# Block turns on VectorE and 32-row value products in the prompt attention of a two-layer decoder step

## The diff under test

- The turns by TensorE are gone. VectorE turns the probabilities in SBUF, one instruction for two heads of a step, in 32x32 blocks: each block is turned in place, so keys of block j stand on the 32 partitions of the query block n they belong to.
- So a value product takes 32 keys of one query block: weights of 32 rows by 64 columns, 128 moving columns, for each key block j, query block n and head e. Where j and n differ, the values have to stand on other partitions: VTK is copied three times, shifted by 32, 64 and 96 partitions (`turn_values`, six DMAs).
- Products are made once for both jp: the order of the steps has jp inside br, and only steps with jp = 1 have products, two by two halves ahead of the next scores. Their sums take all four M banks, one for each n, for two query tiles at a time; outputs are drained once for a group of eight steps. The compressed branch is turned by VectorE and multiplied the same way.
- PB is split in two buffers of different width, PT has one for each query tile; ScalarE and VectorE have no drains of turns any more.
- Four of the eight query rotations go from VectorE to GpSimd (`rope_rest`), between its first steps.
- The shifted copies lie where other things were: some loads of the samples' cache and the second slot of the output weights (`load_out1(sp, 1)`) come after the last product, as does GpSimd's split of the first slot; the samples wait for all prompt outputs.

```diff
-        STEPS = [(gp, i, jp, br) for gp in range(2) for two in ((3, 0), (2, 1)) for jp in range(2) for br in range(2)
+        STEPS = [(gp, i, jp, br) for gp in range(2) for two in ((3, 0), (2, 1)) for br in range(2) for jp in range(2)
                  for i in two]
...
             sp.wait_ge(s_done.sem, 4 * 32)
             for n in range(1, NS):
                 cache(1, n, 1)
+            sp.wait_ge(pv_done.sem, PV_ALL)
+            for n in range(4, NS):
+                cache(1, n, 0)
+            load_out1(sp, 1)
...
+        def turn_values(sp):
...
+            for r in range(1, SUBS):
+                c = 32 * r
+                sp.dma_start(VT[r][0:P - c, :, :, :], VTK[c:P, :, :, :]).then_inc(d_vt, 16)
+                sp.dma_start(VT[r][P - c:P, :, :, :], VTK[0:c, :, :, :]).then_inc(d_vt, 16)
...
             for hu in range(10):
                 scale_probs(pool, hu)
+                if hu in (1, 3, 5, 7):
+                    rope_rest(pool, 4 + hu // 2)
...
+            pool.wait_ge(pv_done.sem, PV_ALL)
             split_lo(S0["out1"], S0["out1"] % 2)
...
+        def rope_rest(pool, m):
+
+            dst, far = P0[:, QR[m], :], SW[:, m % 2, :]
+            pool.wait_ge(d_swq[m % 2], 64 * (m // 2 + 1))
+            rope_g.on(pool.tensor_tensor(far, far, SIN, ALU.mult))
+            rope_g.on(pool.tensor_tensor(dst, P0[:, m, :], COS, ALU.mult))
+            pool.wait_ge(rope_g.sem, rope_g.now)
+            rope_g.on(pool.tensor_tensor(dst, dst, far, ALU.add))
+            pool.wait_ge(rope_g.sem, rope_g.now)
+            rope_p.on(pool.tensor_scalar(dst, dst, SCALE, None, ALU.mult))
...
-                    for x, (jj, e) in enumerate(HEADS):
-                        pe.wait_ge(p_ready.sem, 4 * hu + x + 1)
-                        y = 2 * e + jj
-                        mm = pe.transpose(bank[:, y * P:(y + 1) * P], PB[:, hu % 2, x, kt * P:(kt + 1) * P], IDENT)
...
+            def cmp_values(g):
...
+                for n in range(SUBS):
                     for e in range(2):
-                        r = slice(e * HD, (e + 1) * HD)
-                        c = gp * P + e * HD
-                        mm = pe.matmul(M[r, 2 + hu % 2, jp * 256:(jp + 1) * 256], VTK[:, kt, br, c:c + HD],
-                                       pt_slot(q)[:, e * 256:(e + 1) * 256], start=False, stop=LAST[hu] and kt == i)
-                    pv_done.on(mm)
+                        mm = pe.matmul(M[e * HD:(e + 1) * HD, n, 0:2 * P], CVK[rows32(n), gp, e * HD:(e + 1) * HD],
+                                       TC[gp][rows32(n), two, :, :].rearrange("p i (j e) c -> p e i j c", e=2)[:, e],
+                                       start=True, stop=False)
+                pv_done.on(mm)
+
+            def values(hu, tiles, last):
+                gp, i, _, br = STEPS[hu]
+                pe.wait_ge(p_turned.sem, 2 * hu + 2)
+                for kt in tiles:
+                    for j in range(SUBS):
+                        for n in range(j if kt == i else 0, SUBS):
+                            v = VT[(j - n) % SUBS]
+                            for e in range(2):
+                                c, k = gp * P + e * HD, kt * P + 32 * j
+                                mm = pe.matmul(M[e * HD:(e + 1) * HD, n, (i > 1) * P:(i > 1) * P + P], v[rows32(n), kt, br, c:c + HD],
+                                               PT[i][rows32(n), :, e, k:k + 32], start=False,
+                                               stop=hu % 8 == 7 and kt == i and j == n)
+                if last:
                     pv_done.on(mm)
...
+                    values(hu - 1, kts[0:len(kts) // 2], False)
+                if hu + 2 < len(STEPS):
+                    scores(hu + 2, 0)
+                if kts:
+                    values(hu - 1, kts[len(kts) // 2:], True)
+                if hu + 2 < len(STEPS):
+                    scores(hu + 2, 1)
...
             ss_done.on(mm)
+            pe.wait_ge(o_out.sem, len(PAIRS))
...
+            def turn(hu, jj):
+
+                _, i, jp, _ = STEPS[hu]
+                if jj == 0 and pv_before(hu):
+                    dve.wait_ge(pv_done.sem, pv_before(hu))
+                dve.wait_ge(p_ready.sem, 4 * hu + 2 * jj + 2)
+                p_turned.on(dve.transpose(PT[i][:, 2 * jp + jj, :, :], pb(hu)[:, 2 * jj:2 * jj + 2, 0:(i + 1) * P]))
...
+                turn(hu, 0)
+                if hu + 1 < len(STEPS):
+                    norm(hu + 1, 0)
+                turn(hu, 1)
+                if hu + 2 < len(STEPS):
+                    row_max(hu + 2, 0)
+                if hu + 1 < len(STEPS):
+                    norm(hu + 1, 1)
+                if hu + 2 < len(STEPS):
+                    row_max(hu + 2, 1)
...
             def exps(hu, jj):
                 o, n = 4 * (hu % 2), (STEPS[hu][1] + 1) * P
-                if hu >= 2 and jj == 0:
-                    act.wait_ge(q_fill.sem, q_step[hu - 2] + STEPS[hu - 2][1] + 1)
+                if hu >= 2:
+                    act.wait_ge(p_turned.sem, 2 * (hu - 2) + jj + 1)
```

More of the change, by code:

```diff
@@ L280, in program @@
         WC = [WC0, at("WC1", [P, 16, P], F32, wh_at + S0["out1"] % 2 * SLOT * 4)]
-        (PB, PT, PTB), e = packed(h_at, ("PB", [P, 2, 4, SEQ], F32), ("PT", [P, 4, 512], F32), ("PTB", [P, 4, 512], F32))
-        assert e <= g_at
+        (PBA, PBB), pt_at = packed(h_at, ("PBA", [P, 4, SEQ], F32), ("PBB", [P, 4, 2 * P], F32))
+        assert pt_at + 20480 <= g_at
+        PT = {3: at("PT3", [P, 4, 2, 4 * P], F32, pt_at), 0: at("PT0", [P, 4, 2, P], F32, pt_at + 16384),
+              2: at("PT2", [P, 4, 2, 3 * P], F32, pt_at), 1: at("PT1", [P, 4, 2, 2 * P], F32, pt_at + 12288)}
         QR = (14, 15, 18, 19, 8, 9, 10, 11)
@@ L290, in program @@
             tmp_at, ("CA", [P, N_CA], F32), ("CBF", [P, 3 * P], BF16), ("GT", [P, QT, 48], F32),
-            ("CVT", [P, NCOL], F32), ("CKT", [P, NCOL], F32), ("CVK", [2 * NC, 2, P], F32))
+            ("CVT", [P, NCOL], F32), ("CKT", [P, NCOL], F32), ("CVK", [P, 2, P], F32))
         assert e <= tmp_end, (e, tmp_end)
@@ L327, in program @@
         SECOND_KV = slots("CC_", [s_at + 4096, s_at + 6144] + tiles(8, 9, 10, 11, 13))
-        KEYS = [BEFORE[0:8], BEFORE[8:16]]
+        KEYS = [BEFORE[4:12], BEFORE[12:16] + BEFORE[0:4]]
+        VT = [VTK, at("VT1", [P, QT, 2, 256], F32, wc_at),
+              at("VT2", [P, QT, 2, 256], F32, wh_at + 2 * SLOT * 4 + S0["out1"] % 2 * SLOT * 4),
+              at("VT3", [P, QT, 2, 256], F32, wr_at + (S0["out1"] + 1) % 2 * SLOT * 4)]
         VALS = [BEFORE[16:17] + FIRST_KV[0:7], FIRST_KV[7:8] + SECOND_KV]
@@ L401, in program @@
         c_ready = Count(sem("c_ready"))
+        c_turned = Count(sem("c_turned"))
+        rope_p = Count(sem("rope_p"))
+        rope_g = Count(sem("rope_g"))
+        p_turned = Count(sem("p_turned"))
+        d_vt = sem("d_vt")
         s_done = Count(sem("s_done"))
@@ L1436, in program @@
         PAIRS = [(gp, i) for gp in range(2) for i in range(QT)]
-        STEPS = [(gp, i, jp, br) for gp in range(2) for two in ((3, 0), (2, 1)) for jp in range(2) for br in range(2)
+        STEPS = [(gp, i, jp, br) for gp in range(2) for two in ((3, 0), (2, 1)) for br in range(2) for jp in range(2)
                  for i in two]
-        FIRST, LAST = [hu % 8 < 2 for hu in range(32)], [hu % 8 >= 6 for hu in range(32)]
         HEADS = [(0, 0), (0, 1), (1, 0), (1, 1)]
@@ L1449, in program, with pair_no, pv_before, pb @@
         Q_ATT = len(Q_OF)
[L1450 to L1474, removed]
+        Q_CV = Q_ATT
+        Q_SMP = Q_CV + 2
+        SUBS = P // 32
+        GROUPS = len(STEPS) // 8
+        def pair_no(g, n):
+            return 5 * g + n + 2
+        PV_ALL = pair_no(GROUPS - 1, 3)
+        def pv_before(hu):
+            g, x = hu // 8, hu % 8
+            if x >= 4:
+                return pair_no(g, x % 2)
+            return pair_no(g - 1, 3 if x else 2) if g else 0
+        def pb(hu):
+            return PBB if hu % 2 else PBA
+        def rows32(n):
+            return slice(32 * n, 32 * n + 32)
         KV_TILE = (12, 16)
@@ L1527, in drain_cv @@
         def drain_cv(eng, mine):
-            drains(eng, mine, Q_CV, [(CVK[e * NC:(e + 1) * NC, gp, e * HD:(e + 1) * HD],
-                                      M[e * NC:(e + 1) * NC, Q_CV % 2, (2 * gp + e) * P + e * HD:(2 * gp + e) * P + (e + 1) * HD])
-                                     for gp in range(2) for e in range(2)], [(at_g.sem, 2)])
+            drains(eng, mine, Q_CV, [(CVK[rows32(n), :, :].rearrange("c g d -> c (g d)"), M[0:NC, Q_CV % 2, 0:2 * P])
+                                     for n in range(SUBS)], [(at_g.sem, 2)])
             drains(eng, mine, Q_CV + 1, [(CVS[:, :, :].rearrange("c g d -> c (g d)"), M[:, (Q_CV + 1) % 2, 0:2 * P])])
@@ L1588, in sp_layer1 @@
                 load_page(sp, x + NSTG)
+            turn_values(sp)
             load_out1(sp, 0)
-            load_out1(sp, 1)
             sp.wait_ge(gt_ok.sem, 2)
@@ L1613, in sp_layer1 @@
             for br in range(2):
```

(135 more changed lines are left out.)

1 line of the change is left out of this document (removed).

## What the kernel has to compute

```python
def block(i):                       # 128 queries
    ...
    s = jnp.einsum('bqghd,bngd->bghqn', q, ck) * SCALE
    p_cmp = jnp.where(cvalid, softmax(jnp.where(cvalid, s, NEG_INF)), 0.0)
    o_cmp = jnp.einsum('bghqn,bngd->bqghd', p_cmp, cv)
    ...
    p_slc = softmax(jnp.where(smask, einsum(q_rot, k_sel) * SCALE, NEG_INF))
    o_slc = jnp.einsum('bghqk,bgqkd->bqghd', p_slc, v_sel)
    ...
    p_win = softmax(jnp.where(wmask, einsum(q_rot, wk) * SCALE, NEG_INF))
    o_win = jnp.einsum('bghqw,bwgd->bqghd', p_win, wv)
    o = gates[..., 0:1] * o_cmp + gates[..., 1:2] * o_slc + gates[..., 2:3] * o_win
```

## Baseline

| | before |
|---|---|
| time, median of 3 runs | 1290.61 us (1290.5 to 1293.42) |
| profiled execution, its own time | 1291.27 us |
| its span | 1289.5 us |
| mean granted TensorE clock | 0.997 |
| busy: TensorE, VectorE, ScalarE, GpSimd | 1248.2, 850.2, 718.4, 846.6 us |

### Its profile

One profiled execution on the slowest core, in us unless ns is written; L12 is line 12 of the kernel. 1 busy time (PEld: TensorE's weight loads), 2 busy tenths in 40 slices (PEclk: granted clock), 3 DMA queues, 4 the chain that ended last, 5 costly groups with the idle time before them and its releaser, 6 DMA issues. The chain is left out here.

```text
span 1289.5 us, 27425 instructions
## 1 busy us (share of the span) xinstructions
PE 1248.2 (97%) x10338; PEld 1167.6 (91%) x10338; DVE 850.2 (66%) x1439; ACT 718.4 (56%) x1367; POOL 846.6 (66%) x721
## 2 busy tenths in 40 slices
PE   7999999999999999999999998989999999999997
PEld 6999999999999999899987555657999999999997
DVE  6438588777776866712756677654887777768664
ACT  5512367776675556612323566652686777656565
POOL 6535358888887888944311554451588888887875
PEclk9999999999999999999999999999999999999999
DMA  5332323344333233337864042031233334332221
GB/s 178 110 99 66 100 66 100 100 118 112 99 100 107 91 99 99 115 98 163 197 146 99 18 146 67 2 90 34 66 99 99 99 109 119 102 98 100 99 99 67
DMA packets 188302, 128.11 MB, mean 99 GB/s; under 512 B 31612, under 2 KB 183220, under 8 KB 188174
## 3 DMA queue, kind: packets, MB, share of 16 engines
q1 hardware_dynamic: 188174, 126.40, 34.5%
HBM read 117.82 MB, written 5.38 MB: 96 GB/s over the span
## 5 line engine op out<-in xcount | busy, mean ns | idle before, releaser
L2586 POOL TENSOR_TENSOR WL<-WR,WH 128x512 fp32r<-128x512 f32 x118 | 169.9, 1470 | 196.6 <-ACT WH L613 196.6
L960 PE MATMUL M<-HB,WH 128*128 128x260 f32 x1184 | 232.5, 283 | 1.5 <-issue 0.6
L794 POOL TENSOR_TENSOR WL<-WR,WH 128x512 fp32r<-128x512 f32 x164 | 211.9, 1303 | 20.7 <-ACT WH L786 20.6
L794 POOL TENSOR_TENSOR WL<-WLR,WH 128x512 fp32r<-128x512 f32 x124 | 161.4, 1318 | 58.8 <-ACT WH L786 58.5
L515 PE MATMUL PG<-H,WH 128*128 128x260 f32 x1184 | 194.0, 286 | 2.8 <-DVE P L691 2.3
L960 PEld LDWEIGHTS M<-HB,WH 128*128 128x128 f32 x1184 | 186.5, 188 | 3.5 <-issue 2.0
L960 PE MATMUL M<-HB,WL 128*128 128x260 f32 x656 | 184.6, 281 | 0.0
L960 PE MATMUL PG<-G,WH 128*128 128x260 f32 x672 | 177.5, 283 | 0.0
L960 PE MATMUL PG<-FB,WL 128*128 128x260 f32 x592 | 167.4, 283 | 0.0
L960 PE MATMUL PG<-FB,WH 128*128 128x260 f32 x592 | 167.1, 282 | 0.0
L515 PEld LDWEIGHTS PG<-H,WH 128*128 128x128 f32 x1184 | 161.6, 188 | 4.2 <-issue 2.2
(11 more groups left out here) (341 smaller groups left out, 3045.8 us busy)
## 6 DMA issues: line engine op xcount, KB each, us to landing
WR<-in_w_ffn_in SPq DMA_DIRECT2D x88, 512.0 KB, 4.9
WR<-in_w_in SPq DMA_DIRECT2D x32, 512.0 KB, 4.6
WR<-in_w_ffn_out SPq DMA_DIRECT2D x32, 512.0 KB, 4.5
WR<-in_w_ffn_out SPq DMA_DIRECT2D x16, 384.0 KB, 3.7
WR<-in_w_in SPq DMA_DIRECT2D x18, 256.0 KB, 4.1
WR<-in_w_out SPq DMA_DIRECT2D x8, 512.0 KB, 4.0
PST<-in_cache_kv SPq DMA_DIRECT2D x32, 128.0 KB, 2.2
WR<-in_w_out SPq DMA_DIRECT2D x16, 256.0 KB, 5.5
```

The lines of the kernel that those rows point to most:

```text
L794: u_lo.on(pool.tensor_tensor(four(home(WL, sg, op)), src, four(home(WH, sg, op)).bitcast(F32), ALU.subtract))
L960: mm = pe.matmul(bank, w[:, q * P:(q + 1) * P], x_part(sg, p, other, n, q), start=op in ("A11", "S1", "S2") and q == 0 and n == 0 and w is wh,
L2586: low = pool.tensor_tensor(WL[:, b, cols], WR[:, b, cols], WH[:, b, cols].bitcast(F32), ALU.subtract)
```

## Timing with the edit

The edit cost 1.1% of the run time.

The changed kernel takes 1304.74 us (median of 4 runs, 1303.53 to 1308.67) against 1290.55 us before (median of 4, with one run more than in the table above): ratio 1.0112, 95% interval 1.0084 to 1.0139. It is slower by 14 us. The profiled execution spans 1301.7 us against 1289.5, at a mean granted TensorE clock of 0.965 against 0.997.

A forecast was written before the change was run, and what follows sets the result against it. It took VectorE to set the pace once TensorE was eased: 125 us of work plus 15 to 18 us of waits shrink the stretch from 160 to about 142 us; with 2 us given back, 1290.6 - 16 = about 1274 us, range 1244 to 1315.

The forecast's parts named there:

- The loop of 32 steps: Prompt attention, 700 to 860 us: the stretch was to shrink from 160 to about 142 us.
- TensorE would be eased: Prompt attention: TensorE loses about 91 us of busy time, gains 78 us of small products, so some 13 us less.
- the case that was named for a slower kernel: Prompt attention: small products don't overlap, 2,240 records take 141 us, time about 1335 us; chance of slower 0.33.
- The price of 35 ns a record: TensorE's small products in prompt attention: eight array tiles used in turn, 35 ns a record, 78 us for about 2,240.
- VectorE's sum: VectorE's work in prompt attention: 109.5 - 28.7 (drains) - 8.4 (rotations) + 53 (turns) = 125 us.
- VectorE then sets the pace ... and I add 15 to 18 us of waits between engines: Prompt attention: VectorE's 125 us of work plus 15 to 18 us of waits give a stretch of about 142 us.
- The end: After the last product: later loads and the samples' wait for all outputs give 2 us back.
- The rotations on GpSimd: Prompt attention: VectorE drops four rotations of three passes over 520 elements, 8.4 us less for it.
- The clock: Prompt attention: TensorE's granted clock is 1.00, so only instructions and waits were counted.

## Afterwards

### Why the prediction was wrong

The prediction was 1274 us, faster with a chance of 0.61; the kernel takes 1304.7 us and is 14 us slower. The loop below is the stretch from GpSimd's first multiplication of 128 columns to its last; its end runs from there to the samples' first turn on TensorE.

**Main cause.** Two things are lost against the forecast. The loop of 32 steps, which was to shrink by 18 us, is 2.3 us longer (153.0 against 150.7 us): VectorE's turns moved into a ring of maxima, exponentials and scores that share one score buffer. And the loop now ends 7.2 us later on the side of TensorE (11.6 us against 4.4 from the last multiplication to the samples), because the products of the last two steps (272 records) come in one burst that has only just begun when the loop is over. The first is shown by cutting the turns from 52.5 to 14.2 us, all else kept: 1285.7 us, 19.0 us less, of which the profile puts 11.7 us in the loop, 1.9 at its start and 2.3 at its end. The second is shown by leaving out nine tenths of the products: the end fell back to 4.7 us, and the time to 1292.4 us. The two together were not run, so whether they add is open. The remaining 3.1 us of the 12.6 by which the samples start later lie ahead of the loop. That the turns lie in the path of the loop is shown by the run that cuts them; that this path is a ring is read from the code and the waits below.

**What held.** That TensorE would be eased: its busy time in the stage fell from 148.3 to 113.4 us, more than the 13 us that were forecast. The small products overlap, so the case that was named for a slower kernel (products one after another, 1335 us) did not occur; the kernel got slower in another way. (Its terms add up to 1341 us rather than 1335.) The price of 35 ns a record, taken from the masks, was more than twice what was measured at the full clock, 14 ns; at half the clock it was 26 ns. VectorE's sum held too: 125 us of work forecast, 118.5 us busy in the same window, the turns 52.5 us where 53 were worked out from the maxima.

**The step that failed.** It is "VectorE then sets the pace ... and I add 15 to 18 us of waits between engines". A sum of busy time plus a flat allowance holds for an engine whose inputs lie ready. VectorE's did not. It works in program order: two turns, then two maxima. ScalarE cannot make a step's exponentials before its maxima, TensorE cannot write the next scores before the exponentials have read the bank, and VectorE's next maxima need those scores. A wait of one engine is so a wait of all three: ScalarE waits 78.1 us for maxima where it waited 7.2 before, TensorE 30 us for exponentials where it waited 3.2, VectorE 27 us for scores.

Followed back through the trace from the loop's last multiplication, from each instruction to what released it or to the one ahead of it on its engine, the loop is 54 us on VectorE (20 of them turns), 44 on TensorE (20 products, 21 scores and masks), 38 on GpSimd (21 of them rotations) and 18 on ScalarE; before the change 112 of 151 us were TensorE's. So no engine sets the pace alone. With the turns cut short 18 us of them left this path, and 11.5 us more of TensorE's work, scores and products above all, came into it; that fits a loop which got only 11.7 us shorter for 38.3 us of turns taken out.

In one pair of steps of 9.06 us the first maximum starts 2.35 us after the pair does, behind two turns, with its scores already there, and ScalarE stands idle for 4.92 us (2.97 us in the next pair, which has no outputs to drain). Before, TensorE did the turns ahead of the scores and VectorE only drained a share of them, so a maximum followed its scores soon. The trace before held the hint: 40 of VectorE's 64 maxima had waited for their scores there, 31.4 us in all, and so began as soon as these came; the 53 us of turns were put ahead of them, in front of what the others wait for.

**The end was mis-sized.** It was put at 2 us. Products run one step behind the turns, and products of two steps' heads are made at once, so that the last two steps hold 272 records. They start at 859.6 us, after 2.6 us in which TensorE waited for the turns, and end at 869.5; ScalarE's and VectorE's drains follow, and the samples wait for all of them:

```profile
859.57 0.48 PE L1930 MATMUL M<-PT,VTK 32*64 32x128 f32 x2 [2.62 <-DVE PT L2226]
...
865.92 0.49 PE L1930 MATMUL M<-PT,VT 32*64 32x128 f32 x3 [1.92 <-issue]
...
868.80 0.69 PE L1930 MATMUL M<-PT,VTK 32*64 32x128 f32 x3
...
871.99 1.33 PE L2036 MATMUL M<-BASE,CA 128*128 128x128 f32 x5 [1.35 <-DVE G L2218]
```

Two things make this burst slow, in windows of 2 us of the same trace:

```profile
856.00:858.00 2.00, 0.76 (x8) 0.50 (x8) 1.71 (x5) 1.36 (x7) 2.00 (x4) 1.00 0.00 0
...
860.00:862.00 2.00, 2.00 (x93) 2.00 (x82) 1.36 (x2) 0.00 (x0) 0.91 (x2) 0.50 0.92 270
...
866.00:868.00 2.00, 2.00 (x76) 2.00 (x79) 0.00 (x0) 0.00 (x0) 0.00 (x0) 0.50 0.03 8
```

After TensorE had been mostly idle (0.76 of 2 us busy) its granted clock fell to 0.50, the lower of its two levels (1.2 of 2.4 GHz): the 77 records that start between 860 and 862 us are 26 ns apart, where 128 records between 808.28 and 810.11, at the full clock, are 14 ns apart. And there is a gap of 1.92 us at 864 us that no semaphore explains. A load of instructions (16 KB, on the instruction queue) ran in it, from 863.58 to 864.56 us. In the six runs that keep all products (the changed kernel and five variants of it) there are ten such pauses of more than 0.3 us between one product and the next (0.4 to 4.6 us), and after every one TensorE goes on 1.3 to 1.6 us after a load of this kind has ended. That fits a TensorE that waits for its instructions; no run tests it.

**The start was left out.** 3.1 us come ahead of the second step: the turn of the compressed probabilities (1.25 us) and the first turn (1.20 us) stand before the reciprocal that lets GpSimd go on. The other 0.8 us are there already at 692 us, ahead of the changed steps, and are not explained.

**The rotations on GpSimd** were counted as a plain gain for VectorE (8.4 us). On GpSimd the same four take 21.4 us, stand between its multiplications, and stretch the first seven steps from 35.7 to 44.2 us. That is not the cause of the loss, though: with the rotations alone put back on VectorE these steps took 35.3 us and the kernel still 1304.1 us, since the later steps took back what the first ones gained. Why the later steps gave it back was not taken apart.

**The clock.** The prediction took it as 1.00 throughout. In the loop it fell to 0.66 to 0.87 in most stretches of 20 us, in which TensorE was busy for 12 to 16 us, and the unchanged scores took longer for it. Those of 512 columns, before, after, and with nine tenths of the products left out:

```profile
L1842 PE MATMUL PG<-P 64*128 64x512 f32 x64 | 17.9, 640 | 1.2 <-ACT PB L2388 1.2
```

```profile
L1883 PE MATMUL PG<-P 64*128 64x512 f32 x64 | 21.3, 761 | 2.7 <-ACT PBB L2426 2.2 <-DVE TC L2162 0.2
```

```profile
L1883 PE MATMUL PG<-P 64*128 64x512 f32 x64 | 27.1, 950 | 1.9 <-ACT PBB L2426 1.6 <-DVE TC L2162 0.2
```

All four widths together took 51.4, 64.6 and 80.7 us, and the scores are part of the ring. What this cost the loop stays open. With extra products that nobody reads, which kept the clock at 1.00 for 60 us, the kernel took 1311.1 us, but these products took 38.5 us of TensorE themselves; with nine tenths of the products left out the loop was 5.3 us shorter in spite of a clock of 0.50 in much of it, but with less to do. Neither run separates the two. At the end of the loop an estimate can be made from the record spacings: the first 96 records of the burst take 2.45 us at 0.50 and would take 1.4 at the full clock, the last 90 take 3.15 us where 90 of the same kind took 1.76 up to 813.4 us at the full clock, together about 2.5 us.

On the small products the Trainium skill agrees: its page "TensorEngine Tiling (Array Packing)", section Key Properties, says that tiles operate independently and that different tiles can execute weight loads and matmuls in parallel. Here 128 records start 14 ns apart, while one lasts 264 ns or more.

### What to carry to other kernels

Before moving work from a full engine to one with free time, look for who waits for that engine's next instruction: if it is part of a ring over a single buffer, time put ahead of it in program order is paid for by all engines of the ring (here 38.3 us of turns cost the loop 11.7 us), and the busy sum of the fullest engine says little. An engine for which the others seldom wait (ScalarE 7.2 us in the kernel before) is not free for that; it may be just on time. And ask what is left over when a loop ends: work gathered into bursts behind the last step is exposed in full.

### What the runs showed of the hardware

- Products of 32 rows by 64 columns on eight tiles start 14 ns apart at the full clock (128 records) and 26 ns apart at half of it (77 records); an estimate of 35 ns from the masks' records was far too high.
- VectorE turns f32 in 32x32 blocks at the cost of a maximum over the same elements: 1231 ns against 1200 for 1024 elements a partition, 696 against 687 for 512.
- GpSimd takes 1.28 us for a product or sum of 520 f32 columns and 1.51 us for one with a constant.
- With less to do TensorE was granted a lower clock (0.997 on average before, 0.965 after, 0.943 with nine tenths of the products left out), and unchanged work got longer with it: an f32 score record of 512 columns took 640 ns at 1.00, 761 ns on average in the changed kernel (0.66 to 1.00 in the loop) and 950 ns in the run with few products (0.50 for long stretches).
- In bursts of small products TensorE paused ten times, in six runs, for 0.4 to 4.6 us without a semaphore, and each time went on 1.3 to 1.6 us after a 16 KB load of instructions had ended; whether the one causes the other is not shown.
